# Gating the last two experts' rows where they are copied, splitting them in two f32r halves, and moving one gate's sigmoid

## The chip, the cores and the metric

The kernel runs on one core of one Trainium2 chip. The metric is the time of the whole kernel on the device in microseconds, as the median of several runs. Smaller is better.

## What is computed

One inference step of a small encoder layer over 544 tokens (512 of a new stream, 32 of a running one), width 1024:

```
x += W_o( sig(g_a) * W_A(MLA(h)) + sig(g_b) * W_B(GLA(h)) ),  h = RMSNorm(x)
x += HierMoE(RMSNorm(x));  y = RMSNorm(x)
```

Two parts matter here. The first is the merge of two branches: MLA is attention on a compressed cache, GLA is a gated linear recurrence with four heads, and each branch output is multiplied by the sigmoid of a gate that is itself a projection of h. The second is the mixture of experts: each token picks one of 4 groups and in it two of 8 experts, with weights that come from a softmax (its two gates), and gets

```
y[token] = sum over its two experts e of  gate * ( (silu(x @ w_gate[e]) * (x @ w_up[e])) @ w_down[e] )
```

with 32 experts of hidden width 512. All of it is float32, and the results must come out with nearly float32 accuracy.

## The kernel before

**Products in two halves.** The large products are not computed in plain f32: they split each operand into a high part (its rounding to f32r) and a low part (the rest, again f32r) and add three products: high by high, low by high and high by low (`product_part`, L1038 to L1062; all its matmuls are on L1055, 48 of 128 x 272 for a full product). For a weight tile n, ACT casts the high part (`high`, L1691, on L1696), POOL subtracts to get the low part (`split`, L903, on L909), and PE uses both. The order of the tiles is one list, `WT` (L154), and the order of the results one list, `OUT` (L178). Results go to two PSUM slots in turn: a product may start when the result two places earlier has been read (`take`, L1006, waits on `proj_read`). POOL's split of tile n also waits until the product of tile n-2 is done, whose buffer it takes (L907).

**The branch stage.** In what follows ga5, wa5, gb0, wb0, gb1 are the gate and branch products of `WT` with those numbers, in this order on PE. The gate product is turned into its sigmoid by ACT (`gate_value`, L1902, on L1907) and that frees its slot; the branch product is multiplied by the sigmoid by DVE (`branch`, L2328, on L2337) and that frees the branch's slot. gb0 takes the slot of ga5, wb0 that of wa5.

**The GLA output.** Its five parts (four heads, and the sample group as part 4) are normed by DVE (`normed_output`, L2361: a reciprocal on L2096 and two instructions on L2368; the sample group's two are on L2383), then cut into high halves by ACT (`o_high`, L1959, on L1964) and low halves. `EARLY_LOW = 3` (L124) says how many low halves POOL makes (`low_output`, L914, on L917), right after its split of wa5; the others are made by DVE (L2386 to L2390), which then goes on to wa5's `branch`. wb0 waits for all five (L1052). ACT's order at this place (L1977 to L1989) is: high halves 0, 1 and 2 with other work between them, the sample group's root, high halves 3 and 4, then ga5's sigmoid.

**The experts.** The tokens are sorted into blocks of 64 slots, one for each expert; blocks 32 and up take what overflows. DVE builds one-hot arrays (`is_blk`: which block a token's choice lands in, `lanes`: which of its 64 slots; L2489, L2490), and PE turns them into lists by `on_lanes` (L1493, matmuls on L1498), which sums, for each slot, a value over the tokens that land there. A pair of experts is gathered at a time; `up` (L1538, L1540), `turn_hidden`, `down` (L1554, L1555) follow for each expert. SP loads weights into nine buffers: the first five when the last branch product is done, others step by step (L820 to L871); the first reload waits for the first expert's `up`. For the experts 0 to 29 DVE copies the result to `yo` and POOL scatters it to a DRAM table with two places for each token.

**The last two experts** are not scattered. Their 128 rows (64 slots, two halves of 512 columns stacked on the partitions) are copied to `yo` by ACT (L2070, L2074), and PE brings them to the tokens by matmuls with `pick[s]` (`last_rows`, L1625, matmuls on L1631). `pick[s]` is 128 x 544, and holds at (slot, token) the gate of that token where the slot holds the token, and 0 elsewhere. To build it, DVE makes `last_gates` (one value for each token and each of the two experts, L2519, L2520), PE transposes it into rows (L1528, five transposes for each expert), and DVE compares and multiplies in one instruction (L2536). All of this lies before the first pair of experts. `last_rows` is called for five row tiles and two experts; for tiles 1 to 3 `second_rows` (L1635, on L1642) adds on PE what the table holds as the tokens' second expert. The rest of the table's rows (`zc`) are added by DVE (`add_gated`, L2617), which then adds PE's result (`add_last`, L2624); ACT takes the root mean square, DVE scales (L2635) and SP stores.

DVE's order at the end is: `add_gated(0,0)`, `add_gated(0,1)`, `add_gated(1,0)`, then for each tile i `add_last(i)`, `add_gated(i+2,0)`, and the norm of earlier tiles. PE's order is: the last expert but one's `down`, the last expert's turned hidden rows, `last_rows(0,0)`, the last expert's `down`, `last_rows(0,1)`, then from the second copy on `last_rows(1,0)`, `second_rows(1)`, `last_rows(1,1)`, and for tiles 2 and 3 `last_rows(0,i)`, `second_rows(i)`, `last_rows(1,i)`, and tile 4.

## Time and profile before

| | us |
|---|---|
| median of 3 runs | 1121.83 |
| lowest, highest run | 1120.65, 1122.44 |
| the profiled execution, its own time | 1119.33 |
| span of the profiled execution | 1117.5 |
| TensorE busy | 1028.3 (92%) |
| DVE, ACT, POOL busy | 384.0, 282.0, 221.3 |

The mean granted clock of TensorE was 0.958 of full speed. The span is what the rows below are about; the profiled execution's own time is 1.8 us longer than its span, and the median of the runs another 2.5 us longer. Matmul times overlap in the rows: what a stretch of matmuls takes is read from start to start.

### The profile page before, as it was taken

How to read it: one execution, taken by the hardware profiler on the slowest of the kernel's cores; microseconds unless marked ns; L12 is line 12 of the kernel's file. 1: busy time of each engine (PE TensorE's matmuls, PEld its weight loads, DVE VectorE, ACT ScalarE, POOL GpSimd, SP SyncE). 2: the span in 40 equal slices, each digit the busy share in tenths (PEclk: the TensorE clock that was granted, in tenths of full speed). 3: DMA queues.
4: the chain of work that ended last, by engine and by line, in shares of the span. 5: the costliest groups of instructions: out<-in, count | busy, mean ns of one | idle time of the engine just before them, and what ended most of it. 6: DMA issues, size and time to landing. Idle time of an engine off the chain costs nothing.

```text
span 1117.5 us, 15305 instructions
## 1 busy us (share of the span) xinstructions
PE 1028.3 (92%) x6339; PEld 701.7 (63%) x6339; DVE 384.0 (34%) x729; ACT 282.0 (25%) x455; POOL 221.3 (20%) x127
## 2 busy tenths in 40 slices
PE   8999999999999999999999899988888888778886
PEld 6996777869998879999998333333333333333232
DVE  7246232233587492421344322111111111111017
ACT  5435434346456542222213100000000000000003
POOL 0331122112322363434330011100111110110000
PEclk9999999999999989999999999988888998988898
DMA  8343411212212113253285999999999999999994
GB/s 224 89 91 88 159 39 40 56 38 76 58 48 56 50 57 94 78 165 103 78 352 225 345 427 428 425 427 425 427 427 427 427 428 428 426 429 426 426 412 156
DMA packets 108943, 267.57 MB, mean 239 GB/s; under 512 B 21821, under 2 KB 88797, under 8 KB 95666
## 3 DMA queue, kind: packets, MB, share of 16 engines
q1 hardware_dynamic: 104178, 258.06, 60.1%
q0 software_dynamic: 4704, 8.64, 2.0%
q8 instruction: 46, 0.75, 0.3%
q14 instruction: 15, 0.12, 0.0%
HBM read 256.12 MB, written 18.17 MB: 245 GB/s over the span
## 4 chain that ended last, share of the span: by engine, by line
PE 39%; DMA 23%; DVE 4%; issue 2%; ACT 2%; SPq 0%; DVEq 0%; ACTq 0%
DMA we<-in_w_exp_up 23%; PE proj L1055 17%; PE proj L1538 12%; PE proj L1554 3%; PE bank L1380 1%; PE bank L1430 1%; DVE xsT L2549 1%; PE proj L1336 1%; PE bank L1564 1%; ACT ex L1878 0%; PE proj L1540 0%; PE bank L1031 0%; PE bank L1631 0%; PE bank L1517 0%; SPq L817 0%
## 5 line engine op out<-in xcount | busy, mean ns | idle before, releaser
L1538 PE MATMUL proj<-we,xsT 128*64 128x512 f32 x512 | 255.7, 658 | 61.4 <-DMA we<-in_w_exp_up 51.8
L1540 PE MATMUL proj<-we,xsT 128*64 128x512 f32 x512 | 256.1, 658 | 0.0
L909 POOL TENSOR_TENSOR wlo<-raw,whi 128x1024 fp32r<-128x1024 f32 x68 | 155.8, 2292 | 396.7 <-PE proj L1055 369.1
L1538 PEld LDWEIGHTS proj<-we,xsT 128*64 128x64 f32 x512 | 74.3, 151 | 210.1 <-issue 197.1
L1055 PE MATMUL proj<-hT_hi,whi 128*128 128x272 f32 x688 | 146.6, 295 | 3.8 <-ACT sg L1907 3.8
L1055 PE MATMUL proj<-hT_hi,wlo 128*128 128x272 f32 x688 | 144.6, 292 | 0.0
L1055 PE MATMUL proj<-hT_lo,whi 128*128 128x272 f32 x688 | 144.5, 292 | 0.0
L2541 DVE TENSOR_TENSOR hg<-hg,proj 64x512 f32<-64x512 f32 x32 | 22.1, 690 | 308.8 <-ACT hg L2050 294.0
L2050 ACT ACTIVATE hg<-proj 64x512 f32<-64x512 f32 x30 | 17.8, 592 | 422.0 <-PE proj L1540 422.0
L1554 PE MATMUL proj<-we,hT 128*64 128x512 f32 x256 | 115.2, 592 | 1.1 <-DVE hT L2544 1.1
L1555 PE MATMUL proj<-we,hT 128*64 128x512 f32 x256 | 115.2, 592 | 0.0
L1055 PEld LDWEIGHTS proj<-hT_hi,whi 128*128 128x128 f32 x688 | 109.1, 190 | 6.6 <-ACT sg L1907 4.0
L1055 PEld LDWEIGHTS proj<-hT_lo,whi 128*128 128x128 f32 x688 | 109.0, 191 | 1.6 <-issue 0.9
L1055 PEld LDWEIGHTS proj<-hT_hi,wlo 128*128 128x128 f32 x688 | 108.6, 191 | 1.6 <-issue 0.9
L947 POOL DMA_INDIRECT expert_out<-yo,sidx x30 | 29.9, 997 | 386.7 <-DVE sidx L2561 386.7
L1696 ACT CAST whi<-raw 128x1024 fp32r<-128x1024 f32 x70 | 69.6, 997 | 109.7 <-PE proj L1055 102.1
L1554 PEld LDWEIGHTS proj<-we,hT 128*64 128x64 f32 x256 | 34.9, 137 | 71.3 <-issue 69.3
L1540 PEld LDWEIGHTS proj<-we,xsT 128*64 128x64 f32 x512 | 74.2, 151 | 0.0
L2558 DVE COPY yo<-proj 128x512 f32<-128x512 f32 x30 | 20.8, 692 | 66.1 <-PE proj L1555 66.1
L2211 DVE TENSOR_REDUCE stat<-bank 128x1 f32<-128x128 f32 (+4 forms) x40 | 19.2, 482 | 58.9 <-PE bank L1182 50.3
L1555 PEld LDWEIGHTS proj<-we,hT 128*64 128x64 f32 x256 | 34.9, 137 | 0.0
L1794 ACT ACTIVATE prob<-bank,stat 128x128 f32<-128x128 f32 (+4 forms) x40 | 20.9, 522 | 42.5 <-DVE stat L2211 42.2
(366 smaller groups left out, 1436.6 us busy)
## 6 DMA issues: line engine op xcount, KB each, us to landing
we<-in_w_exp_gate SPq DMA_DIRECT2D x31, 2048.0 KB, 32.2
we<-in_w_exp_up SPq DMA_DIRECT2D x31, 2048.0 KB, 36.8
we<-in_w_exp_down SPq DMA_DIRECT2D x31, 2048.0 KB, 38.8
raw<-in_w_in SPq DMA_DIRECT2D x43, 512.0 KB, 3.8
x_rows<-in_x_prompt SPq DMA_DIRECT2D x8, 512.0 KB, 4.8
raw<-in_w_branch_b SPq DMA_DIRECT2D x8, 512.0 KB, 4.1
raw<-in_w_out SPq DMA_DIRECT2D x8, 512.0 KB, 3.8
zc<-expert_out SPq DMA_DIRECT2D x4, 1024.0 KB, 17.3
```

What stands on the lines that cost most here:

```text
L909: nc.gpsimd.tensor_tensor(lo[:, 0:c], raw[n % NRAW][:, 0:c], hi[:, 0:c].bitcast(F32), ALU.subtract).then_inc(w_split, 1)
L947: pool.indirect_dma_start(out=ys[:, :], out_offset=bass.IndirectOffsetOnAxis(ap=sidx[s][:, 0:1], axis=0), in_=yo[:, s, :], in_offset=None, ...
L1055: mm = pe.matmul(proj[:, slot, half, 0:HALF], w[:, at:at + P], r[:, k, half * HALF:(half + 1) * HALF], start=(m == 0), stop=(m == len(term ...
L1538: pe.matmul(proj[0:SLOTS, s, 0, :], xsT[:, k, cols], wg[:, k * FF:(k + 1) * FF], start=(k == 0), stop=(k == KD - 1))
L1540: mm = pe.matmul(proj[64:64 + SLOTS, s, 0, :], xsT[:, k, cols], wu[:, k * FF:(k + 1) * FF], start=(k == 0), stop=(k == KD - 1))
L1554: pe.matmul(proj[0:SLOTS, s, 1, :], hT2[:, s, k, :], wd[:, k * D:k * D + FF], start=(k == 0), stop=(k == 3))
L1555: mm = pe.matmul(proj[64:64 + SLOTS, s, 1, :], hT2[:, s, k, :], wd[:, k * D + FF:(k + 1) * D], start=(k == 0), stop=(k == 3))
L1696: nc.scalar.copy(whi[n % NHIGH][:, 0:c], raw[n % NRAW][:, 0:c]).then_inc(w_high, 1)
L1794: nc.scalar.activation(prob[u % 3][0:r, 0:n], bank[0:r, u % 2, 0:n], ACT.Exp, bias=stat[0:r, 1, u:u + 1], scale=-1.0, accum_out=stat[0:r, ...
L2211: v.tensor_reduce(stat[0:r, 1, u:u + 1], bank[0:r, u % 2, 0:n], AX.X, ALU.min).then_inc(negmax_ready, 1)
L2541: v.tensor_tensor(hg[0:SLOTS, s, :], hg[0:SLOTS, s, :], proj[64:64 + SLOTS, s, 0, :], ALU.mult).then_inc(done, 1)
L2558: v.tensor_copy(yo[:, s, :], proj[:, s, 1, :])
```

## The change

The sixth gate's sigmoid (ga5) moves on ACT ahead of the high halves 3 and 4, and POOL makes two of the GLA low halves instead of three, so that DVE makes three. For the last two experts, the gate of each slot is summed onto its lane by `on_lanes` (two calls) into `last_slots`, in place of the transposes; `pick[s]` becomes a plain one-hot in f32r; ACT copies the experts' rows times their gate into `yo_hi`, f32r; DVE computes the low half, `yo_lo`, from the same PSUM rows; and `last_rows` runs two matmuls with each half of the rows, the low ones behind a wait for `low_y` in tile 0. `xsb2`, used only for overflow blocks, gets another place.

```diff
-EARLY_LOW = 3
+EARLY_LOW = 2
...
-    last_gates = R("last_gates", [P, NT, 2])
+    last_gates = R("last_gates", [P, 2, NT, 2])
+    last_slots = R("last_slots", [P, 2])
...
+    yo_hi = nc.alloc_sbuf_tensor_at("yo_hi", [P, 2, FF], F32R, offset=YO)
...
-    pick = [U_(f"pick{s}", [P, TOK]) for s in range(2)]
-    xsb2 = U_("xsb2", [P, D])
+    pick = [U_(f"pick{s}", [P, TOK], F32R) for s in range(2)]
+    yo_lo = U_("yo_lo", [P, 2, FF], F32R)
     assert U_.at <= LAST
+
+    xsb2 = nc.alloc_sbuf_tensor_at("xsb2", [P, D], F32, offset=G_FIN + D * 4)
...
         pe.wait_ge(last_gates_ready, 1)
-        for s in range(2):
-            row = proj[:, s, :, :].rearrange("p a b -> p (a b)")
-            for i in range(NT):
-                r = ROWS[i]
-                mm = pe.transpose(row[:, i * P:i * P + r], last_gates[0:r, i, s:s + 1].to_broadcast([r, P]), ident[0:r, 0:r])
-            mm.then_inc(gate_rows_done, 1)
+        on_lanes(proj[:, 0, 0, 0:2], 0, last_gates, True, False)
+        on_lanes(proj[:, 0, 0, 0:2], 1, last_gates, False, True).then_inc(gate_rows_done, 1)
...
             for half in range(2):
                 rows_ = slice(64 * half, 64 * half + 64)
-                mm = pe.matmul(out[0:r, half, :], pick[s][rows_, i * P:i * P + r], yo[rows_, s, :], start=start, stop=stop)
+                pe.matmul(out[0:r, half, :], pick[s][rows_, i * P:i * P + r], yo_hi[rows_, s, :], start=start, stop=False)
+            if i == 0:
+                pe.wait_ge(low_y, s + 1)
+            for half in range(2):
+                rows_ = slice(64 * half, 64 * half + 64)
+                mm = pe.matmul(out[0:r, half, :], pick[s][rows_, i * P:i * P + r], yo_lo[rows_, s, :], start=False, stop=stop)
...
+        gate_value(0, "ga", 5)
         o_high(3)
         o_high(GH)
-        gate_value(0, "ga", 5)
         out_of("wa", 5)
...
         act.wait_ge(all_stored, 1)
+        act.wait_ge(picks_ready, 1)
         act.wait_ge(down_done, NE - 1)
-        nc.scalar.copy(yo[:, 0, :], proj[:, 0, 1, :]).then_inc(last_y, 1)
+        nc.scalar.mul(yo_hi[:, 0, :], proj[:, 0, 1, :], last_slots[:, 0:1]).then_inc(last_y, 1)
...
-        nc.scalar.copy(yo[:, 1, :], proj[:, 1, 1, :]).then_inc(last_y, 1)
+        nc.scalar.mul(yo_hi[:, 1, :], proj[:, 1, 1, :], last_slots[:, 1:2]).then_inc(last_y, 1)
...
-        run(v.tensor_tensor(both_gates, O[:, :, :, NE - 2:NE], gate[:, :, :].unsqueeze(3).to_broadcast([P, 2, NT, 2]), ALU.mult))
-        v.tensor_tensor(last_gates[:, :, :], both_gates[:, 0], both_gates[:, 1], ALU.add).then_inc(last_gates_ready, 1)
+        v.tensor_tensor(last_gates[:, :, :, :], is_blk[:, :, :, NE - 2:NE], gate[:, :, :].unsqueeze(3).to_broadcast([P, 2, NT, 2]), ALU.mult)\
+            .then_inc(last_gates_ready, 1)
...
+        dve.wait_ge(gate_rows_done, 1)
+        v.tensor_copy(last_slots[:, :], proj[:, 0, 0, 0:2])
         for s in range(2):
-            dve.wait_ge(gate_rows_done, s + 1)
-            row_ = proj[:, s, :, :].rearrange("p a b -> p (a b)")[:, 0:TOK]
-            last = v.scalar_tensor_tensor(pick[s][:, :], numbers, G1[:, NE - 2 + s:NE - 1 + s], row_, ALU.is_equal, ALU.mult)
+            last = v.tensor_scalar(pick[s][:, :], numbers, G1[:, NE - 2 + s:NE - 1 + s], None, ALU.is_equal)
...
+        def low_rows(s):
+            dve.wait_ge(last_y, s + 1)
+            v.scalar_tensor_tensor(yo_lo[:, s, :], proj[:, s, 1, :], last_slots[:, s:s + 1], yo_hi[:, s, :].bitcast(F32),
+                                   ALU.mult, ALU.subtract).then_inc(low_y, 1)
+
...
+        low_rows(0)
         add_gated(0, 0)
         step.settle()
         add_gated(0, 1)
+        low_rows(1)
         add_gated(1, 0)
```

## Rows read from the trace of the kernel before

**Rows 1.** The page: GB/s by slice, the chain by line, one group of weight loads.

```profile
GB/s 224 89 91 88 159 39 40 56 38 76 58 48 56 50 57 94 78 165 103 78 352 225 345 427 428 425 427 425 427 427 427 427 428 428 426 429 426 426 412 156
...
DMA we<-in_w_exp_up 23%; PE proj L1055 17%; PE proj L1538 12%; PE proj L1554 3%; PE bank L1380 1%; PE bank L1430 1%; DVE xsT L2549 1%; PE proj L1336 1%; PE bank L1564 1%; ACT ex L1878 0%; PE proj L1540 0%; PE bank L1031 0%; PE bank L1631 0%; PE bank L1517 0%; SPq L817 0%
...
L1055 PEld LDWEIGHTS proj<-hT_lo,whi 128*128 128x128 f32 x688 | 109.0, 191 | 1.6 <-issue 0.9
```

**Rows 2.** Waits of TensorE, 300 to 440 us: total, times, longest.

```profile
PE proj L1055 <- ACT sg L1907: 3.8, 1, 3.8
```

**Rows 3.** Windows: length, busy (count) of PE, PEld, DVE, ACT, POOL; PEclk, DMA, GB/s.

```profile
417.50:421.40 3.90, 0.14 (x2) 0.02 (x1) 2.96 (x5) 2.39 (x4) 1.04 (x1) 1.00 0.40 115
421.40:424.40 3.00, 3.00 (x16) 3.00 (x17) 0.68 (x1) 1.81 (x2) 2.06 (x1) 0.66 0.09 25
424.40:427.50 3.10, 3.10 (x21) 3.10 (x21) 0.00 (x0) 0.00 (x0) 0.32 (x1) 0.78 0.56 135
427.50:433.50 6.00, 6.00 (x50) 6.00 (x49) 0.00 (x0) 1.56 (x2) 2.40 (x1) 1.00 0.16 47
```

**Rows 4.** Timelines of POOL, DVE and ACT around 408 to 422: start, us.

```profile
408.20 7.54 POOL L917 TENSOR_TENSOR ob_lo<-gqk,ob_hi 128x1024 fp32r<-128x1024 f32 x3
415.71 2.83 POOL L909 TENSOR_TENSOR wlo<-raw,whi 128x1024 fp32r<-128x1024 f32 x1
...
411.08 5.22 DVE L2368 SCALAR_TENSOR_TENSOR gqk<-gqk,gains,ors 128x512 f32<-128x512 f32 x2
...
418.87 1.55 DVE L2390 TENSOR_TENSOR ob_lo<-gqk,ob_hi 128x1024 fp32r<-128x1024 f32 x2
...
416.33 1.05 ACT L1964 CAST ob_hi<-gqk 128x1024 fp32r<-128x1024 f32 x1 [5.12 <-DVE gqk L2368]
...
419.41 1.28 ACT L1907 ACT_TABLE_LOAD   x1
420.70 0.62 ACT L1907 ACTIVATE sg<-proj 128x544 f32<-128x544 f32 x1
```

**Rows 5.** Single lines, 380 to 425 us: ns min/median/max, first and last start.

```profile
L2368 DVE SCALAR_TENSOR_TENSOR gqk<-gqk,gains,ors x8: 746/752/2882, 392.1 to 413.4; 128x512 f32<-128x512 f32 x8
...
L2383 DVE SCALAR_TENSOR_TENSOR gqk<-gqk,gains,ors_d x2: 340/918/1496, 417.2 to 418.6; 128x128 f32<-128x128 f32 x2
```

**Rows 6.** Groups by line and form: busy us, mean ns; idle before.

```profile
L2337 DVE TENSOR_TENSOR msum<-proj,sg 128x544 f32<-128x544 f32 x8 | 5.8, 719 | 18.4 <-PE proj L1055 17.5 <-ACT sg L1907 0.9
...
L2541 DVE TENSOR_TENSOR hg<-hg,proj 64x512 f32<-64x512 f32 x32 | 22.1, 690 | 308.8 <-ACT hg L2050 294.0 <-ACT hg L2067 8.4 <-ACT hg L2063 6.3
...
L2023 ACT ACTIVATE h<-bank,st_x 128x1024 f32<-128x1024 f32 x2 | 2.2, 1112 | 0.7 <-PE bank L1468 0.7
```

**Rows 7.** The chain that ended last, in order of time: start, us.

```profile
421.38 116.00 PE proj L1055 x912
...
616.73 1.77 PE bank L1498 x40
...
620.41 1.35 PE proj L1528 x10
...
1098.61 0.86 PE bank L1631 x4
1099.47 1.91 PE bank L1642 x4
```

**Rows 8.** A window of the expert stage, with columns as in rows 3.

```profile
636.00:637.00 1.00, 1.00 (x8) 0.40 (x6) 0.00 (x0) 0.00 (x0) 0.00 (x0) 1.00 0.56 229
```

**Rows 9.** Timelines of DVE and ACT at the end: start, us, [idle before].

```profile
1091.89 3.83 DVE L2617 SCALAR_TENSOR_TENSOR x_rows<-zc,gate,x_rows 128x1024 f32<-128x1024 f32 x3 [5.69 <-DMA zc<-expert_out]
...
1098.66 1.22 DVE L2624 TENSOR_TENSOR x_rows<-x_rows,proj 128x1024 f32<-128x1024 f32 x1 [0.32 <-PE proj L1631]
...
1102.49 1.22 DVE L2624 TENSOR_TENSOR x_rows<-x_rows,bank 128x1024 f32<-128x1024 f32 x1 [1.34 <-PE bank L1631]
...
1093.77 0.59 ACT L2074 COPY yo<-proj 128x512 f32<-128x512 f32 x1 [4.47 <-PE proj L1555]
```

More of the change, by code:

```diff
@@ L465, in _build @@
     hT2 = K_("hT2", [P, 2, 4, SLOTS])
+    YO = K_.at
     yo = K_("yo", [P, 2, FF])
+    yo_hi = nc.alloc_sbuf_tensor_at("yo_hi", [P, 2, FF], F32R, offset=YO)
     W_ = Region(K_.at)
@@ L529, in _build @@
     yo_ready = sem("yo_ready")
+    low_y = sem("low_y")
     ys_zeroed = sem("ys_zeroed")
@@ L685, in _build @@
     expert = T_("expert", [P, 2, NT])
-    both_gates = T_("both_gates", [P, 2, NT, 2])[:, :, :, :]
     extra = T_("extra", [P, NE])[:, :]
@@ L695, in _build @@
     U_ = Region(RT)
-    pick = [U_(f"pick{s}", [P, TOK]) for s in range(2)]
-    xsb2 = U_("xsb2", [P, D])
+    pick = [U_(f"pick{s}", [P, TOK], F32R) for s in range(2)]
+    yo_lo = U_("yo_lo", [P, 2, FF], F32R)
     assert U_.at <= LAST
+    xsb2 = nc.alloc_sbuf_tensor_at("xsb2", [P, D], F32, offset=G_FIN + D * 4)
+    assert G_FIN + 2 * D * 4 <= W_G2 + GH * DK * 4
     numbers = con("rope")
```

## The prediction

> **What bounds the kernel now.** I read the page's slices and chain first [rows 1]: from the 24th of 40 slices to the last but one DMA moves a steady 412 to 429 GB/s, and 23% of the chain is expert weights, most of the rest TensorE. So the kernel has two long stretches. In the first TensorE sets the time. In the second the stream of expert weights does, but it starts when TensorE has finished the branch products, so what moves TensorE before that moves the end by as much. A third, short stretch follows the last weights, where PE, DVE and ACT add the last rows. The change touches all three, so I looked for time lost in each.
>
> In the first stretch the list of waits has one large one for TensorE: 3.8 us for the sigmoid of L1907 [rows 2]. The windows around it show it whole [rows 3]: nearly nothing from 417.5 to 421.4, then 16 matmuls in 3.00 us and 21 in 3.10, where a window at full clock has 50 in 6.00. The granted clock is 0.66 and 0.78 there, a mixture of its two levels (2.4 and 1.2 GHz) behind the idle stretch, and 1.00 afterwards.
>
> The timelines of the other engines say why [rows 4]. gb0 needs the PSUM slot that ga5 filled. ga5 was ready by 414.5 (the 24 matmuls of wa5, 3.0 us at full clock, end at 417.5), but ACT runs its sigmoid only at 420.70, after the high halves of heads 3 (416.33) and 4 and a table load (419.41). The high halves wait for DVE, whose L2368 for head 3 took 5.22 us for two instructions that take 0.75 each elsewhere [rows 5]: POOL's three low halves (from 408.20, 7.54 us) were running. It is not the sigmoid alone, however: POOL splits gb0's weights from 415.71 to 418.54, so with the slot free TensorE would have started at 418.6.
>
> **Step 1, the sigmoid and the low halves.** After the change ACT meets ga5's sigmoid right after the sample group's root. It waits for ga5, 414.5, loads its table (1.28) and runs (0.62): the slot is free at 416.4. POOL has two low halves left: two thirds of 7.54, to 413.2. The split of gb0 then waits for ga5, whose buffer it takes, 414.5, and with at most 2.83 ends by 417.3. TensorE is free at 417.5 and goes straight on. The sigmoid's move alone would give 1.1 less, the low half's alone nothing.
>
> What is late next is wb0, which wants all five low halves and, behind them on DVE, wa5's L2337 (its slot). On ACT the high half of head 3 now stands behind the sigmoid and the cast of wb0's weights, and is done by some 418.5; head 4's follows. On DVE, L2368's second half is released at 413.2 and ends at 414.0. From 416.3 to 418.87 the sample group's reciprocal and its two L2383 took 2.6 us, 1.2 of it a block (1.50 and 0.34 for the same shape [rows 5]); they end at 416.6 with the same block, at 417.5 if POOL's split of gb0 holds them to its end. Then come three low halves instead of two: 1.55 for heads 3 and 4 [rows 4], four fifths of it, 1.24, again for head 2: 2.8. One wait behind POOL's split of wb0, which wa5's end frees at 417.5, is to be added, as L2368 waited: 2.4. So 417.5 + 2.8 + 2.4 = 422.7, and L2337's 0.72 [rows 6] gives 423.4. gb0 takes 6.0 us [rows 3], so wb0 is wanted at 423.5. That is even; I allow 0.15 for a wait there.
>
> The Trainium skill (SBUF — State Buffer, section SBUF: two separate sides) says that a DVE instruction with two SBUF inputs and a GpSimd one exclude each other for a whole instruction. This trace agrees: 0.75 against 2.88 us for L2368 [rows 5]. The rule speaks against giving DVE a low half; the third rival is what it would do here.
>
> Gain: the wait of 3.8, and the slow clock behind it: at 50 matmuls in 6.00 us the two windows with 16 and 21 did 4.45 us of work in 6.10, 1.65 lost. Together 5.45, less 0.15: **-5.3**. No more is to be had there; the lower bound is a second block of 2.4 with its slow clock, 5.45 - 2.4 - 1.65 = 1.4. Behind this point the chain has 116 us of TensorE without a stop [rows 7], the first expert loads hang on its end, and the gain reaches the stream.
>
> **Step 2, gates on lanes.** PE drops ten transposes of the gates, 1.35 us, and adds two calls of on_lanes, 40 instructions. The nearest row, L1498, has 40 such loads and matmuls in 1.77 [rows 7]: +0.42, less if two columns are quicker than 48. Between 0 and 0.42 I take **+0.3**, near the row. No slack follows on TensorE, so the first expert ends that much later, and this passes on: SP reloads buffers on that expert's end, and the stream is not full just then (229 GB/s in one microsecond [rows 8], where later slices have 427). On DVE one small operation goes, a small copy comes, and the two picks lose their PSUM operand; all of it fits ahead of L2549, which waits for the first rows anyway. If that cover went it would cost some 0.2. xsb2 and its new place are used only for overflow blocks, of which there are none: L2541 runs 32 times, once an expert [rows 6].
>
> **Step 3, the last rows.** In the chain a last_rows call takes 0.86 us (four instructions, two halves of the array's rows side by side), and second_rows 1.91 [rows 7]. In f32r a matmul passes once: at 50 matmuls of 272 columns in 6.00 us, 512 columns are 0.23, the halves side by side, high and low 0.46. Each call saves 0.4. DVE gains two operations, 0.69 each by L2541 [rows 6]. The first falls into the 5.69 us in which DVE idles for zc [rows 9]; PE waits for it for some 0.7 where it computed for 0.86, which is even. The second comes after two of the three L2617 (3.83 for three): 1091.89 + 2.56 = 1094.45, just after ACT's copy of the second rows ends (1093.77 + 0.59). From there DVE goes 1095.15, L2617 1096.4, L2624 1097.65, L2617 1098.95, L2624 1100.15, L2617 1101.45, reciprocal, and the third L2624 at 1101.6. PE has the third pick by then: low half 1095.45, second_rows 1097.4, two calls 1098.3, second_rows 1100.2, a call 1100.7. Now it is at 1102.49, where DVE has idled 0.32 and 1.34 on picks [rows 9]. **-0.9**; DVE bounds what follows, in the same order as now. ACT's scaled copy is no dearer than its plain one: half of L2023's 1.11 [rows 6] against 0.59. Bounds: -1.0 (both idles gone, 0.69 added) and +0.3 (matmuls no shorter, the low half partly exposed).
>
> I charge nothing for weight loads: in the window from 427.5 there are 49 loads and 50 matmuls in 6.00 us, both busy throughout [rows 3]. The Trainium skill (TensorE: Matmul & The Clock Gate, section The mechanism) lets a load overlap only when the row group differs. By that rule a load of 0.19 [rows 1] stands before each pass, a call is 0.84, the third pick comes at 1102.1, and the tail gives -0.3. The row speaks against it, and it is in the second rival.
>
> **Sum.** -5.3 + 0.3 - 0.9 = -5.9. Against the profiled execution's 1119.33 (its span of 1117.5 and 1.8 around it) that is 1113.4. The median of the runs is 2.5 higher, 1121.83, so the forecast is 1115.9.
>
> **The rivals.**
> - The wait moves to wb0. For: by my sum the low halves and wa5's slot come just as TensorE wants them. Against: both blocks are already in it. One more gives a front of -1.4 to -3.05 and 1118.2 to 1119.8, about 1118.9. Chance 0.12.
> - The tail gives little: weight loads count, or f32r passes are longer. For: no row has f32r on 64 rows. Against: L1055's rate. Tail -0.3 to 0, 1116.7. Chance 0.20.
> - Slower: a low half is still outstanding when gb0 ends at 423.5. Then POOL's split of gb1 becomes eligible and takes the port to 425.9; a head, the sample group and L2337 (2.3) follow, wb0 starts at 428.2, and the clock falls again. 4.7 + 1.65 against 5.45 now is 0.9 later; with +0.3 and the tail's 0 it is 1123.0. It decides when DVE is some 1.5 later than my sum. Chance 0.03.
> - The change does not do what it says: gb0 waits for something else too, the front gains nothing, 1121.2. Against: TensorE starts just behind the sigmoid, 421.3. Chance 0.05.
>
> **How the numbers follow.** The forecast has 0.60. About 0.2%, 2.2 us, can be told from no change, so faster means under 1119.6: the forecast, the second rival and two thirds of the first, 0.88. Same has 0.10, slower 0.02 (where the third rival and the runs' spread meet). The range goes from the best bounds, 1121.83 - 5.45 - 1.0 + 0, less a run's spread of 1.2, to the middle of the first rival: 1114.0 to 1118.9.
>
> **What would show it.** Right: no wait for L1907 at gb0; granted clock 1.00 from 415 to 440; the first expert load some 5 us earlier; four f32r matmuls of a last_rows call in 0.5 us; DVE's third L2624 without idle before it. Wrong: an idle stretch ahead of wb0 released by DVE; a clock under 1 behind it; a first expert load that is earlier while the last one lands at the old time; or DVE waiting for picks as before.

## The result, and the profile after

The changed kernel takes 1113.93 us (median of 4 executions, 1112.79 to 1114.94) beside 1121.24 for the kernel before (4 executions): a ratio of 0.9934, interval 0.9917 to 0.9951, so 7.3 us less. The forecast was 1115.9, 5.9 less than 1121.83. It was run twice more, beside many more executions of the kernel before: 0.996 (0.9944 to 0.9977) and 0.9955 (0.9937 to 0.9973). All 20 executions of the changed kernel have a median of 1114.88, the 77 of the kernel before in these three comparisons and the first of the experiments 1120.16, so 5.3 less (one execution of the kernel before, 1428.91 at a granted clock of 0.649, is left out here and below).

One more thing is needed to read these numbers: the changed kernel's executions lie in two groups, 14 from 1112.42 to 1115.42 and six from 1117.54 to 1118.28, and the first four were all of the lower one.

The profiled executions stand at 1119.33 before (span 1117.5) and 1114.81 after (span 1112.7), 4.5 less. By stage, from the starts of the instructions named (us; line numbers of the changed kernel are a little higher: L1055 is now L1062, L1631 is L1634 and L1639, L2368 is L2377, L2390 is L2399, L2337 is L2346, L2617 is L2631, L2624 is L2638):

| | before | after | difference |
|---|---|---|---|
| wa4's first matmul | 402.16 | 402.80 | +0.64 |
| first expert load issued (TensorE's branch and output products done) | 562.53 | 557.72 | -4.81 |
| first expert product | 625.93 | 621.50 | -4.43 |
| first product on the last expert's weights | 1068.63 | 1064.52 | -4.11 |
| last store issued | 1115.10 | 1110.35 | -4.75 |

So the front gained 5.45 from wa4 on; 0.38 of it went between the first load and the first product, 0.32 over the expert stream, and the end gave 0.64. wa4 was 0.64 late in this execution; nothing that the change moves in this stage lies ahead of it.

The windows of the branch stage after the change, columns as in [rows 3]:

```profile
403.50:406.50 3.00, 3.00 (x17) 3.00 (x17) 1.66 (x5) 2.98 (x4) 2.57 (x2) 0.59 0.02 5
...
412.50:415.50 3.00, 3.00 (x27) 3.00 (x26) 3.00 (x3) 0.85 (x2) 1.19 (x2) 1.00 0.34 103
415.50:418.50 3.00, 3.00 (x27) 3.00 (x26) 2.96 (x4) 2.54 (x4) 2.41 (x2) 1.00 0.00 0
418.50:421.50 3.00, 3.00 (x27) 3.00 (x25) 3.00 (x2) 1.14 (x2) 3.00 (x1) 1.00 0.59 175
421.50:424.50 3.00, 3.00 (x26) 3.00 (x25) 2.19 (x3) 0.17 (x1) 0.20 (x2) 1.00 0.58 150
424.50:427.50 3.00, 3.00 (x26) 3.00 (x25) 0.00 (x0) 1.39 (x2) 2.33 (x1) 1.00 0.11 30
```

The first row is the start of wa4, at a low granted clock in this execution as in that of the kernel before (0.57 and 0.59 from 402 to 406). Later, where the kernel before stood idle for 3.9 us and then had 16 and 21 matmuls in three microseconds at granted clocks of 0.66 and 0.78, there are now 26 or 27 in every window, at 1.00. The wait for the sixth gate's sigmoid [rows 2] is not in the list of waits any more.

The timelines of POOL, DVE, ACT and PE over the same stretch (start, us; the answers to [rows 4]):

```profile
408.85 4.76 POOL L924 TENSOR_TENSOR ob_lo<-gqk,ob_hi 128x1024 fp32r<-128x1024 f32 x2
...
415.42 2.41 POOL L916 TENSOR_TENSOR wlo<-raw,whi 128x1024 fp32r<-128x1024 f32 x1 [1.81 <-PE proj L1062]
418.43 3.21 POOL L916 TENSOR_TENSOR wlo<-raw,whi 128x1024 fp32r<-128x1024 f32 x1 [0.59 <-PE proj L1062]
424.44 2.39 POOL L916 TENSOR_TENSOR wlo<-raw,whi 128x1024 fp32r<-128x1024 f32 x1 [2.80 <-PE proj L1062]
...
411.73 3.09 DVE L2377 SCALAR_TENSOR_TENSOR gqk<-gqk,gains,ors 128x512 f32<-128x512 f32 x2
...
418.17 4.89 DVE L2399 TENSOR_TENSOR ob_lo<-gqk,ob_hi 128x1024 fp32r<-128x1024 f32 x3
422.98 0.71 DVE L2346 TENSOR_TENSOR msum<-proj,sg 128x544 f32<-128x544 f32 x1
...
411.88 1.28 ACT L1915 ACT_TABLE_LOAD   x1
415.31 0.63 ACT L1915 ACTIVATE sg<-proj 128x544 f32<-128x544 f32 x1 [2.15 <-PE proj L1062]
...
424.13 0.41 PE L1062 MATMUL proj<-ob_hi,whi 128*128 128x272 f32 x2
```

The sigmoid runs at 415.31, as soon as ga5 is there. Its table load is at 411.88, ahead of the wait and so free. DVE has three low halves in 4.89 and its pass over wa5 ends at 423.69, 0.44 before TensorE takes up wb0 at 424.13. The last of these low halves is done by 422.98, 1.46 before POOL's split of gb1 starts (424.44).

The end, from the timelines of PE, ACT and DVE (compare [rows 9]):

```profile
1085.03 0.50 PE L1634 MATMUL bank<-yo_hi,pick 64*128 64x512 f32 x2 [0.25 <-ACT yo_hi L2079]
1085.81 0.49 PE L1639 MATMUL bank<-yo_lo,pick 64*128 64x512 f32 x2 [0.29 <-DVE yo_lo L2625]
1086.24 0.64 PE L1557 MATMUL proj<-we,hT 128*64 128x512 f32 x1
...
1094.15 0.40 PE L1639 MATMUL proj<-yo_lo,pick 64*128 64x512 f32 x2
1094.38 0.39 PE L1634 MATMUL bank<-yo_hi,pick 64*128 64x512 f32 x2
1094.61 0.39 PE L1639 MATMUL bank<-yo_lo,pick 64*128 64x512 f32 x2
...
1084.29 0.69 ACT L2079 ACTIVATE yo_hi<-proj,last_slots 128x512 fp32r<-128x512 f32 x1 [2.93 <-PE proj L1558]
...
1085.01 0.75 DVE L2625 SCALAR_TENSOR_TENSOR yo_lo<-proj,last_slots,yo_hi 128x512 fp32r<-128x512 f32 x1 [2.93 <-ACT yo_hi L2079]
1087.33 2.60 DVE L2631 SCALAR_TENSOR_TENSOR x_rows<-zc,gate,x_rows 128x1024 f32<-128x1024 f32 x2 [1.57 <-DMA zc<-expert_out]
1090.66 0.75 DVE L2625 SCALAR_TENSOR_TENSOR yo_lo<-proj,last_slots,yo_hi 128x512 fp32r<-128x512 f32 x1 [0.73 <-ACT yo_hi L2083]
...
1097.74 1.22 DVE L2638 TENSOR_TENSOR x_rows<-x_rows,bank 128x1024 f32<-128x1024 f32 x1
```

Pairs of picks start 0.23 apart, so a call is some 0.46, where it was 0.86. The third L2638 starts without idle before it; DVE's 0.32 and 1.34 of waiting for picks [rows 9] are gone, and from its second low half on DVE's timeline lists no idle time but 0.29 ahead of the last norm: DVE sets the end.

### The profile page after: what moved, and what is told of

Its sections match the earlier page's. It is cut to its first block, busy times and chain, and to the rows that moved or that the text cites. A ratio compares the mean times of both kernels' runs of the same rounds, so it can differ in the third digit from the quotient of the medians.

```text
span 1112.7 us, 15367 instructions
## 1 busy us (share of the span) xinstructions
PE 1021.7 (92%) x6369; PEld 708.5 (64%) x6369; DVE 386.4 (35%) x732; ACT 281.6 (25%) x455; POOL 218.9 (20%) x126
## 4 chain that ended last, share of the span: by engine, by line
PE 39%; DMA 24%; DVE 4%; issue 2%; ACT 2%; SPq 0%; DVEq 0%; ACTq 0%
DMA we<-in_w_exp_up 24%; PE proj L1062 17%; PE proj L1541 12%; PE proj L1557 3%; PE bank L1387 1%; PE proj L1543 1%; PE bank L1437 1%; PE bank L1567 1%; DVE xsT L2558 1%; PE proj L1343 1%; ACT ex L1886 0%; DVE x_rows L2631 0%; DVE x_rows L2638 0%; PE bank L1038 0%; PE bank L1524 0%
## 5 line engine op out<-in xcount | busy, mean ns | idle before, releaser
L1541 PE MATMUL proj<-we,xsT 128*64 128x512 f32 x512 | 250.5, 647 | 66.5 <-DMA we<-in_w_exp_up 58.0
L1543 PE MATMUL proj<-we,xsT 128*64 128x512 f32 x512 | 250.9, 647 | 0.0
L1541 PEld LDWEIGHTS proj<-we,xsT 128*64 128x64 f32 x512 | 73.1, 148 | 205.4 <-issue 192.2
L1062 PE MATMUL proj<-hT_hi,whi 128*128 128x272 f32 x688 | 146.5, 294 | 0.0
L1062 PE MATMUL proj<-hT_hi,wlo 128*128 128x272 f32 x688 | 144.5, 292 | 0.0
L1062 PE MATMUL proj<-hT_lo,whi 128*128 128x272 f32 x688 | 144.2, 291 | 0.0
L1062 PEld LDWEIGHTS proj<-hT_hi,whi 128*128 128x128 f32 x688 | 109.1, 190 | 2.6 <-issue 1.1
L1062 PEld LDWEIGHTS proj<-hT_lo,whi 128*128 128x128 f32 x688 | 108.8, 190 | 1.6 <-issue 0.9
L1062 PEld LDWEIGHTS proj<-hT_hi,wlo 128*128 128x128 f32 x688 | 108.3, 190 | 1.6 <-issue 0.9
L1543 PEld LDWEIGHTS proj<-we,xsT 128*64 128x64 f32 x512 | 73.1, 148 | 2.4
```

Source lines behind the costliest of these rows:

```text
L1062: mm = pe.matmul(proj[:, slot, half, 0:HALF], w[:, at:at + P], r[:, k, half * HALF:(half + 1) * HALF], start=(m == 0), stop=(m == len(term ...
L1541: pe.matmul(proj[0:SLOTS, s, 0, :], xsT[:, k, cols], wg[:, k * FF:(k + 1) * FF], start=(k == 0), stop=(k == KD - 1))
L1543: mm = pe.matmul(proj[64:64 + SLOTS, s, 0, :], xsT[:, k, cols], wu[:, k * FF:(k + 1) * FF], start=(k == 0), stop=(k == KD - 1))
```

## The experiments

**The parts alone.** Four kernels, built from the one before, share one chip and 31 executions of it (median 1120.05). What a part gives is worked out from the ratio of the executions; the medians alone differ by up to 0.8 from it.

Step 1 alone:

```diff
-EARLY_LOW = 3
+EARLY_LOW = 2
...
+        gate_value(0, "ga", 5)
         o_high(3)
         o_high(GH)
-        gate_value(0, "ga", 5)
```

> The kernel before with only the two edits of step 1 (EARLY_LOW = 2, ga5's sigmoid ahead of high halves 3 and 4). Theory A (the steps as forecast, the rest of the measured 7.3 us is the spread of the runs): 5.3 us faster than before, no wait of TensorE at gb0, granted clock 1.00 behind it. Theory B (the front gave more than idle time and slow clock, for instance by how the expert stream then falls): 6.5 us or more. In the profile A wants the first expert load and the end to be earlier by the same amount within 0.5 us.

Measured 1113.74 (11 executions), 0.9951 (0.9934 to 0.9967): 5.5 less, interval 3.7 to 7.4, which holds the size of theory A and that of theory B. In its profile no wait is left in the branch stage, and the first expert load is 153.4 after wa4, where the kernel before has 160.4. These 7.0 are not all the change's: the granted clock from 402 to 406 is 1.00 in this execution and 0.59 in that of the kernel before. The changed kernel's first profile, at 0.57 there, has 154.9, so some 1.5 of the 7.0 go with the clock at the start of wa4.

The sigmoid's move alone (the last three lines of that diff):

> The kernel before with only ga5's sigmoid moved. Theory A: the slot is free in time, and TensorE then waits some 1.1 us at gb0 for POOL's split of gb0's weights, behind three low halves. If the clock holds through so short a wait, 4.3 us faster; if it falls as before, 2.7. Rival: the low half on POOL matters less than that, the same as with both edits (5.3).

Measured 1116.65 (10), 0.997 (0.9959 to 0.9981): 3.4 less, interval 2.1 to 4.6: the rival's 5.3 is out, both values of theory A are in. The 1.1 us wait at gb0 is not in its profile, which is of the slowest of the ten (1119.67); a wait of 2.0 at ga5 is there, and comes up below.

EARLY_LOW alone (its first two lines):

> The kernel before with only EARLY_LOW = 2. The prediction said that it alone gives nothing. Followed through by DVE's earlier end of head 3 it might give up to 1.5: high half 3 at 414.2, high half 4 at 417.5 behind POOL's split of gb0, table load, sigmoid done by 419.8 instead of 421.3. Theory A as forecast: 0, and the wait at gb0 stays at 3.8 us. Rival: 1.5 us faster and a wait of some 2.3 us, with the slow clock behind it as before.

Measured 1118.22 (12), 0.9982 (0.997 to 0.9995): 2.0 less, not nothing. The timelines of POOL, DVE and ACT in its profile say where from:

```profile
407.33 4.69 POOL L917 TENSOR_TENSOR ob_lo<-gqk,ob_hi 128x1024 fp32r<-128x1024 f32 x2
...
412.25 1.42 DVE L2368 SCALAR_TENSOR_TENSOR gqk<-gqk,gains,ors 128x512 f32<-128x512 f32 x2
...
413.70 1.05 ACT L1964 CAST ob_hi<-gqk 128x1024 fp32r<-128x1024 f32 x1 [3.62 <-DVE gqk L2368]
...
416.94 0.63 ACT L1907 ACTIVATE sg<-proj 128x544 f32<-128x544 f32 x1
```

POOL has finished its two low halves by 412.02, so DVE's two passes over head 3 take 1.42 and not 5.22 [rows 4], the high half behind them starts at 413.70 and not 416.33, and the sigmoid, still in its old place behind it, at 416.94 and not 420.70. That is 2.6 earlier on ACT; POOL's low halves themselves started 0.87 earlier in this execution (407.33 and 408.20), so one low half less on POOL is worth some 1.8.

This profile also shows something new, which the sigmoid's profile has as well. The waits of TensorE:

```profile
PE proj L1055 <- DVEq L2320: 2.0, 1, 2.0
```

TensorE waits 2.0 us for the PSUM slot of ga5, which DVE's update of the sample state frees. That stands on DVE behind the passes over head 2, which took 3.98 here beside POOL's splits. Where it shows up can be read from the fourteen profiles of this study. In four of them (this one, the sigmoid's and two of the changed kernel's below) the granted clock stayed at 1.00 from 394 to 402, wa4 starts 1.2 ahead of DVE's passes over head 2, and the wait is there. In nine the clock is 0.60 to 0.83 from 394 to 398 and there is no wait; in the eight of them with this order on DVE wa4 starts up to 0.7 behind those passes. The fourteenth is the kernel with all three edits, below. The windows of the changed kernel's third profile, of the one with the low picks moved and of the one with all three edits:

```profile
394.00:398.00 4.00, 4.00 (x17) 2.63 (x17) 4.00 (x3) 1.15 (x2) 2.36 (x1) 1.00 0.00 0
...
394.00:398.00 4.00, 4.00 (x7) 1.52 (x5) 3.96 (x4) 0.69 (x1) 0.70 (x1) 0.60 0.00 0
...
394.00:398.00 4.00, 4.00 (x14) 2.25 (x14) 3.96 (x3) 0.78 (x2) 2.36 (x1) 1.00 0.00 0
```

Steps 2 and 3 alone (the diff of the change but for those lines of step 1):

> The change without step 1 (EARLY_LOW = 3 and the sigmoid at its old place; gates on lanes, plain picks, high and low halves of the last rows as changed). Theory A: +0.2 for the lanes and -0.65 for the last rows as the profile of the changed kernel shows them, so 0.4 us faster, not to be told from no change. Theory C (the time beyond the forecast comes from here): 2 us faster.

Measured 1120.38 (12), 0.9999 (0.9989 to 1.0009): nothing that can be told from no change, against -0.4 or -0.6. In the profile the last store is 45.84 after the first product on the last weights, where it was 46.47, so the end does gain 0.63; the first expert product is 63.76 after the first load, where it was 63.40, which takes 0.36 of it. So in the time these two steps have no gain that the executions show; the gain at the end rests on the profiles.

**The change again.**

> The changed kernel itself, once more, so that it stands beside some thirty runs of the kernel before on one chip. Theory A: the steps of the forecast were nearly right in size and the first comparison had few runs of the kernel before, which lay high. The parts measured alone add up to -5.6, so the whole comes out at -5.3 to -6.3 against the median of before, ratio 0.9944 to 0.9953. Theory B: the parts do more together than alone, and the -7.3 of the first comparison holds: ratio 0.9930 to 0.9938.

Measured 1115.20 (8), 0.996 (0.9944 to 0.9977): 4.5 less. Theory B's range lies outside the interval; theory A's is in its lower part, and the measured ratio above it. Three of the eight are above 1117.5, the profiled one (1118.28) among them. Its windows, and then its waits:

```profile
402.00:406.00 4.00, 4.00 (x37) 4.00 (x35) 3.96 (x3) 3.97 (x6) 3.63 (x3) 1.00 0.02 4
406.00:410.00 4.00, 2.02 (x11) 1.91 (x11) 3.65 (x7) 3.97 (x5) 4.00 (x3) 0.61 0.68 206
410.00:415.00 5.00, 5.00 (x28) 5.00 (x28) 4.93 (x5) 1.58 (x2) 2.23 (x1) 0.63 0.56 151
...
1070.00:1080.00 10.00, 8.60 (x34) 3.05 (x32) 0.69 (x1) 0.96 (x2) 0.00 (x0) 0.83 0.97 398
```

```profile
PE proj L1062 <- DVEq L2329: 2.0, 1, 2.0
```

It is the wait at ga5 again, and behind it TensorE goes on at a granted clock of 0.61, mostly the lower of its two levels: 11 matmuls to 410, then 28 in 5 us where 42 would fit. The first expert load is 158.1 after wa4, 3.2 more than in the first profile. A second such stretch lies at 1070 to 1080, and makes the end 47.54 long where the other profiles of this kernel have 45.83 and 45.84. It is not this kernel's own: the profiles of the sigmoid alone and of EARLY_LOW alone have it too (ends of 48.16, where the kernel before has 46.47). Together 4.9, against which wa4 was 1.5 earlier; that puts it in the upper group.

**Low picks behind the down product.**

```diff
-        last_rows(0, 0, True, False)
+        last_rows(0, 0, True, False, low=False)
         pe.wait_ge(hT2_copied[1], PAIRS)
         down(1, w1[2], down_done, down_half)
+        last_low(0, 0, False)
```

> The changed kernel with one thing moved: the first rows' low picks (the only ones that wait for DVE's first low half) stand behind the last expert's down product and no longer ahead of it. Theory: in the changed kernel TensorE stands 0.3 between the high and the low picks, and the down product starts 1.2 behind the first high pick; without the low picks it starts 0.4 to 0.7 earlier, all that follows on PE, ACT and DVE is earlier by as much until DVE's second pass over the first tile (it ends at 1089.9 of the profile) holds it; the idle 0.73 of DVE ahead of the second low half is the most that can be had. Forecast -0.5 against the changed kernel. Rival: the low picks now stand ahead of the second rows' picks and take back what was won: 0 to -0.1.

Measured 1113.40 (12), 0.995 (0.9934 to 0.9966), beside 1115.20 for the change on the same chip; with the two ways through the branch stage mixed in, the medians can't settle some tenths. The profile can: the end is 45.55 long where the change has 45.83, 0.28 less. Its DVE:

```profile
1084.15 2.60 DVE L2643 SCALAR_TENSOR_TENSOR x_rows<-zc,gate,x_rows 128x1024 f32<-128x1024 f32 x2 [2.10 <-DMA zc<-expert_out]
1086.67 0.75 DVE L2637 SCALAR_TENSOR_TENSOR yo_lo<-proj,last_slots,yo_hi 128x512 fp32r<-128x512 f32 x1
```

The idle 0.73 ahead of the second low half is gone, as expected. But zc landed 23.34 after the first product on the last weights, and 22.81 in the changed kernel's first profile; from there DVE has no gap. So half the forecast came, and a DMA holds the rest. In the changed kernel's third profile, below, zc lands at 23.34 as well and the end is 45.84 long, so at the same landing the edit gives 0.29.

**Tile 4's second choice on TensorE, too.** This stands on top of the moved low picks.

```diff
-    second = nc.alloc_sbuf_tensor_at("second", [P, 3, P], F32, offset=W_G2)
+    second = nc.alloc_sbuf_tensor_at("second", [P, 4, P], F32, offset=W_G2)
...
         last_rows(0, 4, True, False)
+        second_rows(4, False)
         last_rows(1, 4, False, True)
...
-            if i + 2 == NT - 1:
-                step.settle()
-                add_gated(i + 2, 1)
```

> The former kernel, and tile 4's second choice too is added by TensorE, with a diagonal of 32 gates, where DVE adds it in a pass of 1.28 now. Theory: from the third tile on DVE bounds the end in the changed kernel (no idle from 1090.66 to 1107.5 but for 0.3), so one pass less on it is 1.0 to 1.3 less at the end, while TensorE's 2.0 for it lies behind its last tile, where it has waited for nothing and is done by 1101.6 + 2.0, ahead of DVE's last addition at 1103.7. Together with the moved low picks -1.5 to -1.9 against the changed kernel. Rival: TensorE's picks bound the tail as much as DVE does, and the four matmuls (slow clock, full f32) push the fifth pick behind DVE: less than -0.5 from this part.

Measured 1114.32 (7), 0.9946 (0.9926 to 0.9965). Between the second low half and the last store lie 18.38 (1091.74 to 1110.12), and 19.69 in the changed kernel (1090.66 to 1110.35): 1.31 less, what was expected of one DVE pass. The profiled execution lost it again to a half-clock stretch under the last expert's first products (matmuls of 1.06 where 0.59 is usual, 1074 to 1078). A second series of this kernel follows below.

**No early low half.**

```diff
-EARLY_LOW = 2
+EARLY_LOW = 0
```

> The changed kernel with EARLY_LOW 0 instead of 2: DVE makes all five low halves and POOL none. This asks how much room is left ahead of wb0, which the forecast called even and the profile shows as 0.46 (DVE's pass over wa5 ends at 423.69, wb0 starts at 424.13). Theory: DVE's two passes over head 3 are no longer blocked (0.75 each), it starts its low halves some 3 us earlier, has two more of them (2.4) and one more block behind a split of POOL (2.4): 0 to 1.3 later than wanted, so 0 to +1.3, likeliest +0.6, with a wait for DVE at wb0 of that length. Rival (the slower one of the forecast): as soon as it is late, POOL's split of gb1 takes the port as well, and the clock falls: +2.4 to +4.0.

Measured 1118.07 (12), 0.9984 (0.997 to 0.9998): 2.9 more than the change on the same chip, the rival's side. Its waits, DVE by form (and behind it the same small operation in the changed kernel), POOL's timeline and two windows:

```profile
PE proj L1062 <- DVE msum L2346: 3.6, 1, 3.6
```

```profile
L2399 DVE TENSOR_TENSOR ob_lo<-gqk,ob_hi 128x1024 fp32r<-128x1024 f32 x4 | 6.8, 1762 | 0.0
...
L2399 DVE TENSOR_TENSOR ob_lo<-gqk,ob_hi 128x256 fp32r<-128x256 f32 x1 | 2.6, 2564 | 0.0
...
L2399 DVE TENSOR_TENSOR ob_lo<-gqk,ob_hi 128x256 fp32r<-128x256 f32 x1 | 0.4, 410 | 0.0
```

```profile
421.71 2.50 POOL L916 TENSOR_TENSOR wlo<-raw,whi 128x1024 fp32r<-128x1024 f32 x1 [3.06 <-PE proj L1062]
```

```profile
420.00:425.00 5.00, 1.57 (x13) 1.35 (x11) 5.00 (x4) 1.56 (x2) 2.50 (x1) 0.93 0.35 101
425.00:430.00 5.00, 4.82 (x21) 4.82 (x22) 0.13 (x1) 0.00 (x0) 0.00 (x0) 0.50 0.36 108
```

The last low half is the sample group's, of 256 columns. It was still outstanding when gb0 ended, POOL's split of gb1 became eligible and started at 421.71, and the small operation took 2.56 us, where it takes 0.41 in the changed kernel. TensorE waited 3.6 and went on at half clock, 21 matmuls in 5 us. The first expert load is 160.07 after wa4, 6.6 more than in the profile with the low picks moved, where the clock from 402 on is the same. This is the slower rival of the prediction, with its place, its releaser and its size (it said a block to the end of that split and the slow clock, 4.7 and 1.65). In its first profile the changed kernel is 0.44 us from a wait at wb0, and 1.46 from this block.

**The state update first.** DVE's update of the sample state moves from behind the passes over head 2 to ahead of them.

```diff
             inverse(ors[h % 2][:, :], ors[h % 2][:, :])
+            if h == 2:
+                dve.wait_ge(last_og, 1)
+                new_state(NT - 1)
...
         normed_output(2)
-        dve.wait_ge(last_og, 1)
-        new_state(NT - 1)
         branch(0, 4)
```

> The changed kernel with DVE's update of the sample state (it frees the PSUM slot that ga5 takes) moved ahead of its two passes over head 2. Theory: the changed kernel goes one of two ways through the branch stage; in one of them TensorE gets to ga5 before DVE, held at head 2 by POOL's splits (3.98 for passes that take 1.42), has updated the state, waits 2.0 and gets the half clock behind it, and these are its executions of 1117.5 and more. With the update first that way is gone: no wait at ga5, the first expert load 153.5 to 155 after wa4 in the profile, median 1114.0 to 1114.6, no execution above 1116. Rival: the executions of 1117.5 and more have another cause, and a share of them stays (median 1115, some above 1117).

Measured 1116.37 (9), 0.9963 (0.9949 to 0.9978). The profile, of an execution of 1113.51, has no wait at ga5, and its first load is 154.1 after wa4. It doesn't test the move, though: its clock is 0.69 from 394 to 398, and with the clock down there no kernel here has the wait. (The kernel with all three edits does test it, see there.) But seven of the nine executions are above 1116, a larger share than of the changed kernel's. The theory that this wait makes the upper group has fallen as far as the times go. That the kernel is slower than the changed one is not shown: the interval of the changed kernel on this chip, 0.9937 to 0.9973, overlaps this one.

**The change a third time, beside it.**

> The changed kernel a third time, beside the two above on one chip. Theory: two groups again, most executions at 1112.8 to 1115.3 and some at 1117.5 to 1118.3; median 1114 to 1115.3, ratio 0.9945 to 0.996. Rival: one broad group.

Measured 1114.77 (8), 0.9955 (0.9937 to 0.9973), with five executions from 1112.42 to 1115.42 and three from 1117.58 to 1117.85: two groups. The profiled execution took 1114.12, the lower group, and it has the 2.0 wait at ga5. The windows show what is missing:

```profile
406.00:410.00 4.00, 2.02 (x17) 1.91 (x17) 3.65 (x7) 3.98 (x5) 4.00 (x3) 1.00 0.53 164
410.00:415.00 5.00, 5.00 (x43) 5.00 (x42) 4.96 (x4) 2.11 (x3) 2.79 (x2) 1.00 0.67 185
```

The same wait, the same 2.02 of busy time from 406 to 410, and the granted clock stayed at 1.00: the load is 155.7 after wa4. So the wait costs its 2.0 (without it the load came 153.5 after wa4, in the profile with the moved low picks), and the drop of the clock behind it another 2.4 (158.1 against 155.7).

**All three edits.** The low picks, the fourth choice and the state update in one kernel.

> The changed kernel with all three edits: the state update first, the first rows' low picks behind the last down product, tile 4's second choice on TensorE. Theory: the three add up, as they lie in different places: median 1114.3 - 0.3 - 1.3 = 1112.7 (1112.0 to 1113.2) and below both kernels; ratio to before 0.9935. Rival: the last tail edits are given back by a later landing of the rows, or the state update is not what made the slow executions: 1113.5 to 1114.5.

Measured 1111.65 (6, from 1109.62 to 1113.32), 0.9923 (0.9906 to 0.994), on the same chip as 1114.77 and 1116.37 above. It has the lowest median of the study: no execution is in an upper group, and the end is 43.76 long. Its granted clock is 1.00 from 394 on, as in the four profiles with the wait at ga5; here there is none, and the first load is 154.1 after wa4. In this profile, then, the earlier state update takes that wait away. To see which edit made the time, the two tail edits alone ran again.

> The two tail edits without the state update, once more. By itself the state update did not take the slow executions away (1116.4), yet the kernel with all three edits came to 1111.65 in six executions. Theory: the state update does nothing that lasts, and what all three gain is the tail (-0.3 and -1.3): this kernel has two groups like the changed one, the lower at 1111 to 1114, median 1112 to 1114.3. Rival: the three together are worth more than the tail: the median stays at 1114.3 or above, 2.5 over all three.

Measured 1114.42 (6), 0.9938 (0.9914 to 0.9961). Its end is 44.09 long, so the tail edits give 1.74 against the change in profiles whose clock holds at the end; DVE's timeline has one pass over tile 4 in place of two:

```profile
1090.07 0.75 DVE L2640 SCALAR_TENSOR_TENSOR yo_lo<-proj,last_slots,yo_hi 128x512 fp32r<-128x512 f32 x1
...
1098.64 1.27 DVE L2646 SCALAR_TENSOR_TENSOR x_rows<-zc,gate,x_rows 32x1024 f32<-32x1024 f32 x1
```

The medians of the two series are 1114.32 and 1114.42, 2.8 above all three, which is the rival's number. The state update thus seems to help in one combination and to hurt in the other (1116.37 beside 1114.77), with 6 and 9 executions. Neither is shown: these series ran on other chips than all three, and in both pairs the intervals overlap (0.9914 to 0.9961 beside 0.9906 to 0.994 in the first). Why the executions differ is open: there is no profile of one from state_first's upper group. The half-clock stretch under the last expert, which four of the fourteen profiles have and which makes the end some 1.7 longer, is a candidate that nothing here tests.

## Why the prediction was right or wrong

**The time.** The step that failed is the one from the sum to the time: "The median of the runs is 2.5 higher, 1121.83, so the forecast is 1115.9". The sum itself is borne out within the noise: -5.3 over all executions (the means differ by 5.2, with a standard error of 0.5), and the first comparison's interval (-9.3 to -5.5) holds -5.9 as well. The base was the median of three executions, and the 77 have 1120.16, 1.7 lower; whether those three were high by chance or by their chip is not on record. The forecast lay 2.0 above the measurement, and that splits up: 1.7 from the base and 0.9 from the first four executions of the changed kernel, which were all of the lower group, while 6 in 20 are not (luck), less 0.6 because the sum promised that much too large a gain. From 1120.16 the same sum gives 1114.26, and the median of 20 is 1114.88. The range hung on the same three executions: its low end, 1114.0 (its terms add up to 1114.18), took from them the base and "a run's spread of 1.2", where the 77 lie between 1116.97 and 1123.85, up to 3.2 below their median and 3.7 above it. The first measurement lies 0.07 under that end.

**Step 1** (-5.3): right. Alone it gave 5.5; in the first profile the front gained 5.45 from wa4 to the first load, the whole of the two terms, and there the clock at the start of wa4 was low before and after alike. The cause is the one argued: the clock is 1.00 from 406.5 on, and the slot is free before TensorE wants it, a little sooner than worked out, since the table load that was put behind the wait for ga5 ran ahead of it. The allowance of 0.15 for wb0 was not needed (0.44 to spare; "that is even" was close). What is wrong in it is the sentence on the halves of the step: "the low half's alone nothing" was -2.0 (interval -3.4 to -0.6). The sigmoid alone was put at 1.1 less than the whole, -4.2; -3.4 was measured, and its interval, -4.6 to -2.1, holds -4.2. The prediction had the reason in its own rows: the high halves, and the sigmoid behind them, wait for L2368, and L2368 waited for POOL's third low half. It had followed POOL's queue only to its split of gb0 there. What no row showed was the wait at ga5, which two of the three profiles of the changed kernel have, and the profile of before has not: in those two the front gained 2.26 and 4.70.

**Step 2** (+0.3, 0 to 0.42): right, and nearer 0.2. From the first load to the first product it is 0.38 more in the first profile, 0.36 with steps 2 and 3 alone, but 0.17 of that lies ahead of the last call of on_lanes for the lists (55.05 behind the first load before, 55.22 after), in the output products, which the change leaves alone; why is open. Behind it the way to the first product is 8.56 where it was 8.35. The chain shows the two new calls at 1.54 us for 40 where ten transposes took 1.35 [rows 7]:

```profile
615.77 1.54 PE proj L1505 x40
```

**Step 3** (-0.9): right in mechanism, 0.3 too large. -0.63 or -0.64 in each profile whose clock held. The terms that were mis-sized are in the lines of the end above. The first low half was "even", and the down product starts 1.21 after the first pick (1085.03 to 1086.24), where it was 1.06. ACT's scaled copy was "no dearer" and takes 0.69 where the plain one took 0.59 [rows 9], in both calls. DVE's low half takes 0.75 and not 0.69, and TensorE waits for it. So the second low half starts 26.14 behind the first product on the last weights, where 25.82 was worked out, and the third L2638 is 0.25 behind the place worked out. The price of a call came as said, 0.46: 0.23 from pass to pass.

**Weight loads.** Charged with nothing, and they cost nothing: loads of 0.19 run under passes that start 0.23 apart. By the rule of the Trainium skill (TensorE: Matmul & The Clock Gate, section The mechanism) a load on the rows in use would have stood ahead of each pass, and a call would have been 0.84 by the prediction's estimate. The trace disagrees: the next pass's load on a half of the rows starts at 1094.15, together with the matmul on the same half. The timeline of the loads:

```profile
1094.15 0.19 PEld L1634 LDWEIGHTS bank<-yo_hi,pick 64*128 64x128 f32 x2
1094.38 0.19 PEld L1639 LDWEIGHTS bank<-yo_lo,pick 64*128 64x128 f32 x2
```

**The rivals.** The wait at wb0 is not there in any of the three profiles of the change. "The tail gives little" (-0.3 to 0) is as far off as the forecast, with 0.64 halfway between, and wrong in its reason: neither loads nor passes were longer. The slower rival was a real mechanism: two more low halves on DVE brought it out, in the shape described. The prediction had it when DVE is some 1.5 later than its sum; in the first profile the last low half is done 1.46 before POOL's split of gb1 starts. Its rule on the port, that such a DVE and such a GpSimd instruction exclude each other for a whole instruction (the Trainium skill, SBUF — State Buffer, section SBUF: two separate sides), is what that run shows once more: 2.56 us for an operation of 256 columns that stands beside POOL's split (421.71 to 424.21) to its end.

## What to carry to other kernels

Set a forecast against as many executions of the kernel before as there are: a base of three was off by 1.7, the sum of the three steps by 0.6. When a stall has two causes in one queue, follow each of them alone through every engine that waits behind it; "alone it gives nothing" is a claim with a sum of its own. And when a stall goes, find the margin of what comes next: here 0.44 us lay between the gain and the next wait, and 1.46 between it and a block that made this wait 3.6 with half clock behind it.

## What the hardware showed that was not expected

A wait of 2.0 us on TensorE was followed by a granted clock of 0.61 to 0.63 over 9 us in one execution and by 1.00 in another, of the same kernel and with the same busy time in the window around the wait (2.02 in 4.00); ahead of it the granted clock was 1.00 in both from 394 on. The other two profiles with this wait show the fall as well (0.58 from 406 to 410 with EARLY_LOW alone, 0.50 from 410 to 415 with the sigmoid alone).

And two engines' race for the port goes with the wait: in all four profiles that have it, DVE's passes over head 2 and POOL's split, two operations that don't depend on each other, start within 0.65 us and the passes take 3.98 or 3.99 in place of 1.42. In the profile with the moved low picks DVE was 2.3 ahead, and there was no wait. DVE and POOL in the changed kernel's third profile, and then in that one:

```profile
402.99 3.98 DVE L2377 SCALAR_TENSOR_TENSOR gqk<-gqk,gains,ors 128x512 f32<-128x512 f32 x2
403.61 4.50 POOL L916 TENSOR_TENSOR wlo<-raw,whi 128x1024 fp32r<-128x1024 f32 x2
...
400.50 1.42 DVE L2389 SCALAR_TENSOR_TENSOR gqk<-gqk,gains,ors 128x512 f32<-128x512 f32 x2
402.81 3.61 POOL L916 TENSOR_TENSOR wlo<-raw,whi 128x1024 fp32r<-128x1024 f32 x2
```

POOL's split starts 1.8 behind wa4 in both (401.81 and 403.61, 401.01 and 402.81). So how far TensorE is ahead of DVE, and with it the clock before wa4, seems to decide whether the two meet.
